# Forgetting attention: decays and causal mask as one identity product per head

## The diff under test

The decays go to a tensor in DRAM. For each pair SyncE issues eight transfers (two heads, four blocks) that repeat the row's first 128(i+1) numbers on all 128 partitions. GpSimd adds the mask to the last 128 keys of each block, for both heads at once, and signals the pair as ready. TensorE adds the finished bias with one identity product per head. There are three bias buffers: pair 0 has its own and is loaded during the stage before; pairs 1 and 2 are loaded after that stage; each later pair when the maxima of the pair two before it are done. The loads of the output weights come behind those of pairs 0 to 2. Two scratch buffers move.

```diff
+        k.decays = nc.dram_tensor("forget_decays", (12, S), F32).ap()
...
+    def load_bias(sp, c):
+        if c >= 3:
+            sp.wait_ge(maxed, by_head(4 * (c - 2) + 3, 1))
+        for h in range(2):
+            for i in range(4):
+                n = P * (i + 1)
+                sp.dma_start(BIAS(c)[:, h, row(i)], k.decays[2 * c + h:2 * c + h + 1, 0:n].broadcast_to([P, n])).then_inc(
+                    bias_in[c % 3], 16)
+
     def sync(k, sp):
+        if fox:
+            load_bias(sp, 0)
+            for s in k.phase_end.values():
+                sp.wait_ge(s, k.phase_index["input_projection_b"] + 1)
+            load_bias(sp, 1)
+            load_bias(sp, 2)
         load_columns(k, w, 0, D)
+        for c in range(3, fox):
+            load_bias(sp, c)
+
+    def pool(k, pool):
+        for c in range(fox):
+            pool.wait_ge(bias_in[c % 3], 16 + 128 * (c // 3 + 1))
+            for i in range(4):
+                own = BIAS(c)[:, :, row(i).stop - P:row(i).stop]
+                ins = pool.tensor_tensor(own, own, k.causal.unsqueeze(1).broadcast_to([P, 2, P]), ALU.add)
+            ins.then_inc(bias_ready, 1)
...
-        if n == 0:
-            pe.wait_ge(k.bf_in, 32)
+        if i == 0:
+            pe.wait_ge(bias_ready, c + 1)
         for h in range(2):
-            rows = slice(64 * h, 64 * h + 12)
-            head = 64 * h + 2 * c + h
-            pe.matmul(score(n, h), k.ident[rows, head:head + 1].broadcast_to([12, P]), NEGC[rows, :keys(n)], start=False, stop=False)
-        for h in range(2):
-            pe.matmul(score(n, h)[:, i * P:], k.ident, k.causal, start=False, stop=True).then_inc(scored, 1)
+            pe.matmul(score(n, h), k.ident, BIAS(c)[:, h, row(i)], start=False, stop=True).then_inc(scored, 1)
...
         sp.wait_ge(logged, 3)
-        sp.dma_start(NEGC[64:76, :], NEGC[0:12, :]).then_inc(k.bf_in, 16)
+        sp.dma_start(k.decays, NEGC[0:12, :]).then_inc(k.bf_in, 16)
+        sp.wait_ge(k.bf_in, 32)
```

More of the change, by code:

```diff
@@ L794 @@
 A_PT = A_A
-A_PR = A_TMP
+A_SPREAD = A_TMP + 2 * S
+A_PR = A_TMP + 4 * S
 A_SP = A_K + 6 * S
+FOX_BIAS = P * (1 + 2 + 3 + 4)
+assert 4 * FOX_BIAS <= 2 * S + 6 * S + 2 * S and A_TMP + 8 * S <= WORDS
 assert A_SP + 2 * S <= A_SCR
@@ L1119, in attention_output @@
     QM, KM, VM = view(M, A_QM, 2, S), view(M, A_KM, 2, NM), view(M, A_VM, 2, NM)
-    NEGC, MIX, Y = view(M, A_NEGC, S), view(M, A_MIX, KD, S), view(M, A_Y, KD, S)
-    PT, PTM, PR, SP = view(M, A_PT, 2, 8, S), view(M, A_PT, 2, 4, S), view(M, A_PR, 4, S), view(M, A_SP, 2, S)
+    MIX, Y = view(M, A_MIX, KD, S), view(M, A_Y, KD, S)
+    PT, PTM, PR, SP = view(M, A_PT, 2, 8, S), view(M, A_PT, 2, 4, S), view(M, A_PR, 4, S), view(M, A_SPREAD, 2, S)
     top, total, scale = view(M, O_SML, 4), view(M, O_SML + 4, 4, 4), view(M, O_SML + 20, 4, 4)
@@ L1124, in attention_output @@
     keys = lambda n: P * (units[n][1] + 1) if n < NF else NM
+    BIAS = lambda c: view(M, A_B if c == 0 else A_SP + 2 * FOX_BIAS * ((c - 1) % 2), 2, FOX_BIAS)
+    row = lambda i: slice(P * i * (i + 1) // 2, P * (i + 1) * (i + 2) // 2)
+    if fox:
+        bias_in, bias_ready = k.x_in[1:4], k.attention["ready"]
+        k.attention_count["ready"] += fox
     bank_of = lambda b: k.bank[b if b < 6 else b - 6]
@@ L1145, in attention_output @@
     out = lambda c: MIX[:, c if c < fox else 6 + c - fox, :]
-    def sync(k, sp):
-        load_columns(k, w, 0, D)
+    def load_bias(sp, c):
[6 more added lines that the diff above has]
+                    bias_in[c % 3], 16)
+    def sync(k, sp):
+        if fox:
+            load_bias(sp, 0)
[3 more added lines that the diff above has]
+            load_bias(sp, 2)
+        load_columns(k, w, 0, D)
+        for c in range(3, fox):
[7 more added lines that the diff above has]
+            ins.then_inc(bias_ready, 1)
     def scores(pe, n):
@@ L1377, in scalar @@
                 joint_square_scalar(k, act, post.joint, b, b)
-    return Phase(f"attention_output{L}", sync=sync, tensor=tensor, vector=vector, scalar=scalar)
+    return Phase(f"attention_output{L}", sync=sync, tensor=tensor, vector=vector, scalar=scalar, pool=pool if fox else None)
 SEVEN_ORDER = (1, 2, 6, 5, 7, 4, 3)
@@ L2888, in diff_attention @@
         k.attention[x] for x in ("scored", "maxed", "raised", "ready", "turned", "copied", "valued", "taken"))
-    m0, t0, u0, h0 = (k.attention_count[x] for x in ("scored", "turned", "copied", "valued"))
+    m0, t0, u0, h0, r0 = (k.attention_count[x] for x in ("scored", "turned", "copied", "valued", "ready"))
     score = lambda m: k.psum[:, 1024 * m:1024 * m + T_ALL]
@@ L2904, in turns @@
     def turns(pe, u):
-        pe.wait_ge(ready, u + 1)
+        pe.wait_ge(ready, r0 + u + 1)
         if u >= 1:
```

## The computation

```python
def forgetting_attention(q, k, v, log_f):
    c = jnp.cumsum(log_f, axis=1)
    ...
    def block(args):
        i, qi, ci = args
        ...
        logits = jnp.einsum('bthd,bshd->bhts', qi, k).astype(jnp.float32) * scale
        logits = logits + ci[..., :, None] - cT[..., None, :]
        mask = kpos[None, :] <= qpos[:, None]
        logits = jnp.where(mask, logits, -jnp.inf)
        p = jax.nn.softmax(logits, axis=-1).astype(v.dtype)
        return jnp.einsum('bhts,bshd->bthd', p, v)
```

## The kernel as it stood

| what | value |
|---|---|
| median of three runs | 2535.95 us (2533.66 to 2541.5) |
| profiled execution | 2539.48 us, span 2537.7 us |
| TensorE matmul busy (PE) | 2412.0 us, 95% |
| VectorE busy (DVE) | 1644.3 us, 65% |
| ScalarE busy (ACT) | 577.5 us, 23% |
| GpSimd busy (POOL) | 180.3 us, 7% |
| first scores of the changed stage | 774.55 us |
| PE busy from 775 to 816 and from 816 to 858 us | 38.96 of 41 and 40.59 of 42 us |
| POOL busy from 775 to 858 us | 0 |

### One profiled run, no edit

One profiled execution on the slowest core, in us unless ns is written; L12 is line 12 of the kernel. 1 busy time (PEld: TensorE's weight loads), 2 busy tenths in 40 slices (PEclk: granted clock), 3 DMA queues, 4 the chain that ended last, 5 costly groups with the idle time before them and its releaser, 6 DMA issues.

```text
span 2537.7 us, 48962 instructions
## 1 busy us (share of the span) xinstructions
PE 2412.0 (95%) x21192; PEld 1930.0 (76%) x21192; DVE 1644.3 (65%) x2861; ACT 577.5 (23%) x1086; POOL 180.3 (7%) x146
## 2 busy tenths in 40 slices
PE   8998999999999999999998989998888898999998
PEld 5945999988786448999884755457888746888887
DVE  5539999955444459999645564566656447777733
ACT  2122222110003421222101043224443322212101
POOL 0001111000000001110000000003322100000000
PEclk9999999999999999999999989999999999999999
DMA  5325767333221027765324202200000023223222
GB/s 173 125 83 149 167 166 173 80 85 112 84 84 35 1 67 184 173 154 129 96 82 152 68 17 64 59 1 3 4 4 4 26 95 116 91 76 100 63 77 76
DMA packets 253869, 221.97 MB, mean 87 GB/s; under 512 B 9671, under 2 KB 251752, under 8 KB 253656
## 3 DMA queue, kind: packets, MB, share of 16 engines
q1 hardware_dynamic: 232242, 197.78, 25.3%
q0 software_dynamic: 21120, 20.97, 5.7%
q10 hardware_dynamic: 294, 0.09, 0.0%
HBM read 216.71 MB, written 2.10 MB: 86 GB/s over the span
## 4 chain that ended last, share of the span: by engine, by line
PE 73%; DVE 19%; issue 4%; DMA 1%; SPq 1%; ACT 1%; POOL 0%; DVEq 0%; POOLq 0%; ACTq 0%
PE psum L2439 15%; PE psum L1783 11%; PE psum L619 7%; PE psum L3349 6%; PE psum L1450 5%; PE psum L1446 4%; PE psum L1228 4%; PE psum L2128 2%; PE psum L3904 2%; PE psum L2069 2%; DVE sbuf L2254 2%; DVE sbuf L2257 1%; DVE sbuf L2271 1%; DVE sbuf L2255 1%; DVE sbuf L2269 1%
## 5 line engine op out<-in xcount | busy, mean ns | idle before, releaser
L2128 PE MATMUL psum<-sbuf 128*128 128x128 f32 x3920 | 446.3, 276 | 4.0 <-DVE sbuf L2251 3.7
L2128 PEld LDWEIGHTS psum<-sbuf 128*128 128x128 f32 x3920 | 441.0, 192 | 9.3 <-issue 6.9
L2439 PE MATMUL psum<-sbuf 128*128 128x256 f32 x1716 | 371.0, 379 | 0.4 <-DVE sbuf L2467 0.4
L2439 PEld LDWEIGHTS psum<-sbuf 128*128 128x128 f32 x1716 | 325.9, 190 | 45.1 <-issue 0.7
L1783 PE MATMUL psum<-sbuf 128*128 128x256 f32 x1232 | 267.7, 381 | 3.7 <-DMA sbuf<-in_w_up_dram 3.7
L1783 PEld LDWEIGHTS psum<-sbuf 128*128 128x128 f32 x1232 | 235.1, 191 | 35.9 <-DMA sbuf<-in_w_up_dram 3.7
L3349 PE MATMUL psum<-sbuf 64*64 64x64 f32 (+1 forms) x5952 | 211.2, 224 | 33.5 <-DVE sbuf L3741 10.2
L3349 PEld LDWEIGHTS psum<-sbuf 64*64 64x64 f32 x5952 | 196.3, 136 | 45.3 <-issue 25.6
L619 PE MATMUL psum<-sbuf 128*128 128x512 f32 (+3 forms) x560 | 205.5, 524 | 0.3 <-issue 0.3
L619 PEld LDWEIGHTS psum<-sbuf 128*128 128x128 f32 (+2 forms) x560 | 104.5, 188 | 93.0 <-issue 87.0
L2491 DVE TENSOR_TENSOR sbuf<-sbuf,psum 128x256 f32<-128x256 f32 x84 | 33.8, 420 | 166.7 <-PE psum L2439 164.9
(11 more groups left out here) (335 smaller groups left out, 3328.3 us busy)
## 6 DMA issues: line engine op xcount, KB each, us to landing
sbuf<-in_w_mod_dram SPq DMA_DIRECT2D x24, 1024.0 KB, 5.2
sbuf<-in_w_ffn_gate_dram SPq DMA_DIRECT2D x22, 1024.0 KB, 6.7
sbuf<-in_w_ffn_up_dram SPq DMA_DIRECT2D x22, 1024.0 KB, 7.1
sbuf<-in_w_ffn_down_dram SPq DMA_DIRECT2D x32, 704.0 KB, 6.0
sbuf<-in_w_up_dram SPq DMA_DIRECT2D x22, 1024.0 KB, 7.3
sbuf<-in_w_out_dram SPq DMA_DIRECT2D x12, 1024.0 KB, 6.8
sbuf<-in_w_in_dram SPq DMA_DIRECT2D x12, 1024.0 KB, 5.7
sbuf<-in_w_down_dram SPq DMA_DIRECT2D x16, 704.0 KB, 6.0
```

The costliest lines, as they stand in the source:

```text
L2128: mm = pe.matmul(k.psum[:, at:at + P], weights(g, m, p, q), moving(m, p, q), start=q == 0 and p in (1, 2) and m in (1, 2, 5, 3), stop=q == ...
L2439: mm = pe.matmul(bank_of(g, p), wt[:, q, :], rhs_of[p][:, q, :], start=q == 0, stop=q == UNITS - 1)
```

## On the chip

Change in run time: +0.19%.

| what | before | changed |
|---|---|---|
| median, 20 runs each | 2535.94 us | 2540.86 us |
| ratio, 95% interval | 1 | 1.0019 (1.0011 to 1.0026) |
| profiled execution, span | 2537.7 us | 2538.7 us |
| first scores of the stage | 774.55 us | 777.50 us |
| first scores to the turning of pair 5's last block | 85.57 us | 88.60 us |

The kernel became slower, by 2.8 to 6.6 us (the interval times 2535.94 us). A single profiled execution can't show that in its span: TensorE reached its first `L619` product 4.0 us later in the changed kernel's trace (30.79 against 26.80 us), in code that is the same. So the stage is compared from its own first scores. "Turning" is the transposing of the exponentials by TensorE, `L1222` after the change (`L1192` before), and "x8" of it is the last block of a pair.

What follows compares the result with a forecast made beforehand. The prediction took TensorE to bound the kernel in this stage; -3.8 us over six pairs, -0.4 in the first block and +2.3 of mask wait gave about -2 us, so 2534 us, range 2528 to 2545.

Steps and rivals of the forecast that it cites:

- The gain of the product: In the attention stage, the full-height identity product gives back 0.64 us per pair of heads, plus about 0.4 us at first.
- some 10 + 2.5 us should just fit: For later pairs, spreading 1.3 MB in eight overlapping transfers (10 us) plus masking (2.5 us) fits within a pair's 14.7 us.
- the wait for pair 0: At the stage's start, TensorE waits about 2.3 us after the first scores for GpSimd's mask of pair 0.
- strongest other way: Spreads run in turn, 8.5 us per 384 KB; pairs 1-5 each wait 5-10 us; kernel ends near 2570 us.

## Review

### Why the prediction was wrong

I forecast 2534 us, some 2 us less than before; the kernel took 2540.86 us, 4.9 us more (ratio 1.0019, 1.0011 to 1.0026). **The main cause is that the finished bias comes too late, so that TensorE waits for it.** The attention stage is timed here from its first scores to the last turning, in which TensorE transposes the exponentials of the last block of pair 5. With the new product alone, its waits taken away, the stage took 81.79 us and the kernel 0.9987 of the time before (0.9977 to 0.9997). With the waits, the stage took 88.60 us. Before it was 85.57 us. Of the 3.0 us more, 3.5 came at the start and 0.7 in the three rounds (from the last turning of one pair to that of the next) that wait for the bias of pairs 3 to 5; the two rounds whose bias is in time gave back 1.2.

- **The gain of the product: right, a little less than forecast.** I reckoned that identity products over 128 partitions cost twice as much by column as rows of 12 partitions for two heads in separate halves, and that dropping the mask product still left 0.64 us per pair of heads and 0.4 us at the start, 4.2 us in all. Measured without waits: 14.71 to 14.15 us per pair, and 85.57 - 81.79 = 3.8 us in all. The Trainium skill, "TensorE: Matmul & The Clock Gate", Part 3, says that matmuls in different row groups run concurrently. The traces agree: in steps of 128 keys, the rows of 12 partitions for two heads rose by 0.21 us, the full-height product by 0.42 us.
- **The step that failed: "some 10 + 2.5 us should just fit" into a pair's 14.7 us.** The step was that a pair's rows are spread and masked while TensorE works on one pair. The spread of a pair's rows, 1.3 MB in eight transfers, took 12.7 us for pair 3 and 13.8 us for pair 5, and the four masks 2.8 us: 15.6 and 16.7 us from the maxima that free the buffer to the product that waits. I took one 384 KB broadcast, 8.5 us in the trace before, and let the others overlap almost for free; but it is 5.2 us from the first issue of pair 3 to the end of the last, and the last transfer landed 7.45 us later. The room also shrinks with the gain, since a pair that doesn't wait takes 14.15 us. The Trainium skill, "DMA: Bandwidth & Descriptors", Anatomy of one DMA, gives 2.0 us plus bytes over 436 GB/s for one transfer issued by GpSimd, which would be an estimate of 5 us for 1.3 MB. No run here spreads the rows from GpSimd; the eight transfers issued by SyncE moved about 103 GB/s (1.31 MB in 12.7 us).
- **Pairs 3 to 5 gave their gain back.** The three rounds in which TensorE waits for their bias took 14.81, 14.77 and 15.26 us, against 14.71 before. With the loads started a pair earlier, pair 3's into a buffer more, they took 14.15 us each and the stage 85.94 us; the three rounds alone were worth 2.4 us.
- **The start: the wait for pair 0 was right, but two costs were left out.** I counted 2.3 us for the mask of pair 0; TensorE waited 2.40 us. The sum had nothing for the lower clock behind that wait: the products from there to pair 1's first scores took 10.54 us, 8.95 with the waits taken away, so 1.6 us. And pair 1's rows are spread only from the stage's start, take 12.1 us, and with 2.8 us of masks hold its first product until 15.0 us after the first scores. From the first scores to the turning of pair 0's last block it was 15.52 us instead of 12.02 before and 11.04 without waits, so 4.5 us are lost there. Masking pair 0 earlier alone saved none of it: the wait moved to pair 1, grew to 4.89 us, and the stage took 89.40 us. Of pair 1's load I had asked only whether it fits into a pair; its start at the stage's beginning was in the change. Loading pair 1 earlier alone was not run; as an estimate it would save only some 0.5 us (4.5 less the wait of 2.4 and the 1.6 of the lower clock, which would both stay).
- **The forecast of the strongest other way named the right mechanism**, transfers that come late for pairs 1 to 5, but at 2570 us it was far too dear: the waits for pairs 1, 3, 4 and 5 are 1.0 to 1.8 us, not 5 to 10, and part of each falls where TensorE would have waited for the exponentials anyway (0.68 us before). Pair 2 had no wait.
- **What is ruled out.** With the old products kept and all transfers, masks and later weight loads run beside them, the stage took 85.56 us and the kernel 0.9999 of the time before. So TensorE isn't slowed by the work and the traffic beside it.
- **What stays open.** Up to pair 5's last turning the stage grew by 3.0 us, which lies in the 2.8 to 6.6 us of the ratio. In the profiled executions 1.7 us of it came back right behind, since the kernel before ran its next products at the lower clock and the changed one didn't (last section). Whether that happens in most of the timed runs is not shown, and the ratios speak against it: up to the last turning, the difference to before of each of the five kernels that were timed beside it lies inside the interval of its ratio, but with the 1.7 us taken off, that of the changed kernel (1.35 us) and that of the one with pair 0 masked earlier (2.15 us) fall below theirs, which begin at 2.8 us. If it does happen, some 3.5 us of the 4.9 lie elsewhere, and single traces, which differ by up to 4 us in code that is the same, can't place them.

### What to carry to other kernels

Work taken off the busiest engine is a gain only if what replaces it arrives in time, every round: add up the whole loop, from the event that frees the buffer through all issues, the last landing and the follow-up work to the engine that waits, and set it against the round as it will be after the gain. Here 15.6 us stood against 14.15 us, and one more buffer, with its loads a pair earlier, ended these waits. Ask the same of the first round, where nothing is loaded ahead: removing the first wait there was worth nothing, because a second load that starts at the same moment held the work just behind.

### What the runs showed of the hardware

Two short idle gaps of TensorE cost more here than their length. In the changed kernel the 2.40 us wait was followed by a granted clock of 0.50, the lower level (1.2 GHz). The windows view (us, PE busy, granted clock, DMA share, GB/s):

```profile
777.50:781.40 3.90, 1.50 (x10) 0.98 0.18 46
781.40:784.40 3.00, 3.00 (x10) 0.50 0.34 127
784.40:793.00 8.60, 7.56 (x35) 0.99 0.57 193
```

There the product over 256 keys took 2.07 us instead of 1.13, and up to pair 1's first scores the lower clock cost 1.6 us. At the end of the stage it went the other way. Before, TensorE stood 2.16 us until pair 5's last exponentials, and the first output products behind that gap ran at the lower clock:

```profile
860.12 1.40 PE L1192 MATMUL psum<-sbuf 128*128 128x128 f32 x8 [2.16 <-ACT sbuf L1349]
861.31 3.27 PE L1228 MATMUL psum<-sbuf 128*128 128x512 f32 x4
```

After the change, `L1222` took 1.07 us at 866.10 us, behind a gap of 1.60 us, and the same output products ran behind it:

```profile
867.00 1.88 PE L1258 MATMUL psum<-sbuf 128*128 128x512 f32 x4
```

The four kernels with the new product all had 1.60 us there and a granted clock of 1.00 behind it; the two with the old products had 2.16 and 2.17 us and, over 5 us, 0.66. In these six traces, one of each kernel, the shorter gap went with 1.7 us less.

It is not shown that the length of a gap alone decides, and other stretches of the same traces, in code that all six kernels share, speak against it. Early in the program, gaps of 1.48 and then 1.00 us (1.47 and 1.00 in the changed kernel's trace) stand ahead of the same 16 products. They ran at a granted clock of 1.00 in the trace of the kernel before and at 0.50 for their first 5 us in that of the changed kernel, which is most of the 4.0 us by which it came later to `L619`:

```profile
19.86 7.10 PE L641 MATMUL psum<-sbuf 128*128 128x512 f32 x16 [1.00 <-DVE sbuf L498]
```

and in the changed kernel's trace:

```profile
20.84 10.11 PE L641 MATMUL psum<-sbuf 128*128 128x512 f32 x16 [1.00 <-DVE sbuf L498]
```

Behind the attention stage a gap of 2.08 us was followed by 0.63 over 4 us in the trace of the kernel before (from 945.02 us) and by 1.00 in that of the changed one (from 949.33 us). So gaps of about 1.5 us and of 2.08 us were followed by the lower clock in one execution and not in another, and a gain of this kind is not to be counted on from one trace.
